# Two-layer decoder trunk on one core: the layers' boundary regrouped over PSUM banks, second value transposes moved by nine products, last head's subtraction ahead of a copy

## The chip, the core and the metric

One NeuronCore of a Trainium2 chip runs the whole kernel. The metric is the device time of one execution in microseconds. The engines are named as in the profile: PE is TensorE (matrix products; transposes are products with an identity), DVE is VectorE, ACT is ScalarE, POOL is GpSimd and SP is SyncE, which issues the DMAs.

## What is computed

The reference, cut to what matters here:

```python
h = x                                                    # 1024 tokens x 1024 channels, fp32
h = h + gated_deltanet_branch(rmsnorm(h, norm_w[0]), ...)   # layer 0, 8 heads; ends with o @ w_out
u = rmsnorm(h, norm_w[1])                                # layer 1 starts here
proj = u @ w_in                                          # q, k, v, gate: 1024 x 4096
# for each head, with keys s < query t only:
z = q @ k.T * scale
tail = cumsum from the right of log_sigmoid(-z), without its own term
A = exp(log_sigmoid(z) + tail)
o = (A @ v) * silu(gate)
h = h + o @ w_out
out = rmsnorm(h, final_norm_w)
```

## The kernel before, in words

Everything is kept transposed (channels on partitions), in eight blocks of 128 channels; a row of tokens is two halves of 512. Each fp32 operand is split into a rounded upper part ("hi", made by ACT) and the rest ("lo", made by DVE or POOL by a subtraction), and one product of 128x512 is three matmuls: hi·hi, lo·hi, hi·lo. Every engine has its order written out by hand in one function; semaphores join them.

**The boundary.** Layer 0 ends with 16 short groups (`last_group`, L560, 6 matmuls each) in the PSUM banks 0, 1, 2, 4, 6, 7 in turn. DVE adds each to the residual x (`add_output`, L1879; the semaphore `proj_taken` counts them), ACT scales x by the norm's weight and rounds it (`input_hi`, L1256), and DVE or POOL makes the lo parts (`input_lo`, L1702 and L1706 on DVE, L1188 on POOL). Layer 1's input projection works on pairs of weight blocks with a Strassen-like scheme of seven half-size groups, named p1 to p7, of 12 matmuls each (`pair_products`, L698; order p1, p6, p2, p7, p5, p4, p3). It needs sums and differences of input blocks: `sums_t` makes three for each j of 0 to 3 (used by p7, p6, p4; DVE L1725, L1729, L1732), `difference_t1` makes the one for p5 (DVE L1713). The first pair (q and k of head 0) is not done that way but in four ordinary groups of 24 matmuls (`plain_products`, L671, groups g = 0 to 3, banks 0 and 1 in turn). Between them stand `late_squares` (L2534), the sums of squares for the norm; its last matmul (L2536) lets ACT compute the inverse rms (L1282, L1284).

Factors of weights are numbered f: `factor_hi(f)` (ACT L624) and `factor_lo(f)` (POOL L640); f = 0 to 3 serve the plain groups, f = 4 is the weight of p1 of the first pair in the scheme, f = 5 of its p6. The semaphore `s_lo` counts `factor_lo`, and a group waits for its own. ACT copies a finished plain group out of PSUM by `take_plain` (L1538), and DVE then scales q and k of head 0 and splits them (L2113 to L2121) for the first scores (PE L2559).

**A head of layer 1** (`attend(h, follow)`) has eight steps s, from the longest block of queries to the shortest. Heads 0 to 6 mix in the projection of the next head (`fill.to(n)`: up to n matmuls of it); head 7 (`follow` false) mixes in the first output products. In a step PE does scores (L2559) of step s + 2, transposes the weights `stick` of step s in two parts of up to four blocks (`transpose_a(h, s, 0)` and `(h, s, 1)`, L2572) into bank 6, and weighs the values. In step 0 it also transposes the values in two halves into bank 7 (`transpose_v`, L2598); the second half waits until DVE took the first (`scale_v`, L2134). DVE does the softplus sum (L2147), the scan (L2154), the subtraction (`exponent`, L2161), and copies the transposed weights out (`copy_aT`, L2169); ACT exponentiates (L1603). Scores of step s + 3 overwrite the bank from which `exponent` of step s + 1 reads, so they wait for it.

Of the kernel before, what the change touches and what calls it, by code (L numbers as in the profile page):

```python
# [78 lines left out]
FIRST_FILL = (12,) + (6,) * (H - 1)  # L79

# [28 lines left out]
def build(nc, x, norm_w, a_w_in, a_conv_w, a_a_log, a_dt_bias, a_o_norm, a_w_out,  # L109
# [15 lines left out]
    with ExitStack() as ctx:  # L125
# [511 lines left out]
        def factor_lo(f):  # L637
# [10 lines left out]
        LO_POOL = [(name, j) for name in ("p5", "p7", "p4") for j in range(KB // 2)]  # L648
# [3 lines left out]
        T_ORDER = [("p5", j) for j in range(HALF_KB)] + [(name, j) for j in range(HALF_KB) for name in ("p7", "p6", "p4")]  # L652
        HI_ORDER = [(name, j) for name in ("p1", "p2") for j in range(HALF_KB)] + \
            [("b12", 0)] + [(name, j + (name == "b12")) for j in range(HALF_KB - 1) for name in ("b12", "p5")] + \
            [("p5", HALF_KB - 1)] + [("p3", j) for j in range(HALF_KB)] + \
            [(name, j) for j in range(HALF_KB) for name in ("p6", "p7")] + [("p4", j) for j in range(HALF_KB)]

        def plain_products(first, last):

            for m in range(first, last):  # L660
                g, k, part = m // MMS, m % MMS // 3, m % 3
                name = (("p1", "p2"), ("b12", "p3"))[g // 2][k // HALF_KB]
                if k == 0 and part == 0:
                    PE.wait_ge(s_lo, 2 * (g % 2) + 2)
                    if g < 2:
                        PE.wait_ge(proj_taken, LAST_GROUP + 2 * KB - 3 + g)
                    else:
                        PE.wait_ge(pair_act, g - 1)
                if part == 0:
                    PE.wait_ge(ub_lo_dve, LO_DVE.index((name, k % HALF_KB)) + 1)  # L670
                mm = PE.matmul(psum[:, g % 2], ring((w_hi, w_hi, w_lo)[part], 2 * (g % 2) + k // HALF_KB)[:, k % HALF_KB],  # L671
                               right(*((u_hi, t_hi), (u_lo, t_lo), (u_hi, t_hi))[part], name, k % HALF_KB),
                               start=k == 0 and part == 0, stop=k == KB - 1 and part == 2)
                if k == KB - 1 and part == 2:
                    mm.then_inc(pair_ready, 1)

        def pair_products(p, first, last):

            for m in range(first, last):
                g, j, part = m // GROUP, m % GROUP // 3, m % 3  # L680
                name, f = ORDER[g], first_of(p) + g
                if j == 0 and part == 0:
                    PE.wait_ge(s_lo, f + 1)

                    if name in ("p2", "p5"):
                        PE.wait_ge(pair_act, 2 * p + (3 if name == "p2" else 4))
                    elif name in ("p7", "p4", "p3"):
                        PE.wait_ge(pair_dve, 5 * p - 5 + {"p7": 1, "p4": 2, "p3": 3}[name])
                    elif p > 1:
                        PE.wait_ge(pair_dve, 5 * p - 5 - (1 if name == "p1" else 0))  # L690
                    else:
                        PE.wait_ge(pair_act, 3 if name == "p1" else 4)
# [354 lines left out]
        def _(pool):  # L1047
# [149 lines left out]
            factor_sums(1)  # L1197
            input_lo("p5")
            input_lo("p7")
# [31 lines left out]
        def _(act):  # L1231
# [273 lines left out]
            for i in range(2 * KB):  # L1505
# [11 lines left out]
                elif cb < HALF_KB:  # L1517
                    scaled_b12(cb)
                    input_hi("b12", cb)
                    if cb > 0:  # L1520
                        input_hi("p5", cb - 1)
                elif cb == HALF_KB:
                    input_hi("p5", HALF_KB - 1)
                    input_hi("p3", 0)
                else:
                    input_hi("p3", cb - HALF_KB)
# [8 lines left out]
            def take_plain(g):  # L1535

                act.wait_ge(pair_ready, g + 1)
                A.activation(b_raw[:, g % 2, half_range(g // 2)], psum[:, g % 2], ACT.Copy).then_inc(pair_act, 1)  # L1538
# [35 lines left out]
            sums_hi(2)  # L1574
            sums_hi(3)
            take_plain(2)
# [113 lines left out]
        def _(dve):  # L1690
# [19 lines left out]
            def difference_t1(j):  # L1710
                dve.wait_ge(b12_done, j + 1)
                dve.wait_ge(col_done, 1)
                V.scalar_tensor_tensor(out=right(o_raw, t_raw, "p5", j), in0=xT(j)[:, half_range(0)],  # L1713
                                       scalar=minus_col[:, j:j + 1], in1=b12[:, j], op0=ALU.mult, op1=ALU.add
                                       ).then_inc(t_made, 1)

            def sums_t(j):
# [4 lines left out]
                n = HALF_KB + 3 * j  # L1722
# [364 lines left out]
            for i in range(2):  # L2087
# [3 lines left out]
            V.tensor_scalar(minus_col[:, :], cols[:, NORM_COL + KB:NORM_COL + KB + HALF_KB], -1.0, None, ALU.mult  # L2091
                            ).then_inc(col_done, 1)
            for i in range(2, 2 * KB):
# [3 lines left out]
                if KB < i <= KB + HALF_KB:  # L2097
                    input_lo("b12", i - KB - 1)
                    difference_t1(i - KB - 1)
# [3 lines left out]
            for j in range(HALF_KB):  # L2103
                sums_t(j)
                if j > 0:
                    input_lo("p6", j - 1)
            input_lo("p6", HALF_KB - 1)
# [79 lines left out]
            def attend(h, follow):  # L2187
# [8 lines left out]
                if not follow:  # L2196
                    for s in range(NC):
# [121 lines left out]
        def _(pe):  # L2319
# [282 lines left out]
            def attend(h, follow):  # L2602
                fill = Fill(None if not follow else lambda m: project(h + 1, m, m + 1), 1)
                for s in range(NC):
# [94 lines left out]
```

## Time and profile before

| | |
|---|---|
| median of 3 runs | 1309.57 us (1309.38 to 1310.67) |
| the profiled execution, own time | 1308.67 us |
| its span in the trace | 1306.7 us |
| mean granted PE clock | 0.995 |
| layer 1's boundary (last `last_group` to first p1) | about 698 to 736 us |
| heads 0 to 6, a period of 59.4 us | about 761 to 1178 us |
| head 7 | about 1178 to 1224 us |

All times of the trace count from the span's start; 2.0 us of the execution lie outside the span. An engine's idle time costs something only where the chain to the end runs through it.

### The profile page before, as it was taken

Reading aid. Unit: us, or ns where it says so; the run is one execution under the profiler, and the core shown is the slowest. Engines: PE = TensorE matmul, PEld = TensorE weight load, DVE = VectorE, ACT = ScalarE, POOL = GpSimd, SP = SyncE. Lnnn points to the kernel's source line nnn. Section 1 sums busy time; section 2 is a strip of 40 time slices with the busy share of each in tenths; the row PEclk is TensorE's granted clock in tenths of the full one; section 3 lists DMA queues with packets and bytes.
Section 4 is the critical chain, followed back from the end, with each engine's and each line's share of the span. In section 5 each row is a group of like instructions: output and inputs, shape, how many; then the busy total and the mean of one; then the engine's idle time right before and its main releaser. Section 6 shows DMA issues by size and latency. Waiting matters only on the chain.

```text
span 1306.7 us, 18255 instructions
## 1 busy us (share of the span) xinstructions
PE 1257.5 (96%) x6701; PEld 1047.9 (80%) x6701; DVE 947.2 (72%) x1749; ACT 704.8 (54%) x1185; POOL 587.8 (45%) x380
## 2 busy tenths in 40 slices
PE   6998999999999999999997999999999999998997
PEld 5777788888888888878886778888888888886786
DVE  5587888888788888883349768787877777786313
ACT  6354456464656364643336665666665666665203
POOL 6533353443434333432128685656647375622400
PEclk9999999999999999999998999999999999999999
DMA  7311111201111110234225021211111111228503
GB/s 189 87 35 31 33 49 34 61 21 49 49 49 49 49 49 25 65 130 147 72 56 181 6 59 30 75 49 49 50 49 49 49 49 49 81 61 278 178 1 129
DMA packets 106858, 91.42 MB, mean 70 GB/s; under 512 B 3105, under 2 KB 92306, under 8 KB 106770
## 3 DMA queue, kind: packets, MB, share of 16 engines
q1 hardware_dynamic: 106770, 90.25, 22.9%
q8 instruction: 54, 0.88, 0.3%
q14 instruction: 34, 0.28, 0.1%
HBM read 66.65 MB, written 23.59 MB: 69 GB/s over the span
## 4 chain that ended last, share of the span: by engine, by line
PE 73%; DVE 13%; ACT 6%; issue 3%; POOL 3%; DMA 1%; DVEq 0%; SPq 0%; ACTq 0%; POOLq 0%
PE psum L532 23%; PE psum L698 19%; PE psum L712 5%; PE psum L2585 5%; DVE late L1839 3%; PE psum L2559 3%; PE psum L2572 2%; PE psum L2469 2%; PE psum L671 2%; DVE late L1836 2%; PE psum L2490 2%; DVE stick L2154 1%; PE psum L2500 1%; ACT late L1357 1%; PE psum L2423 1%
## 5 line engine op out<-in xcount | busy, mean ns | idle before, releaser
L532 PE MATMUL psum<-u_hi,w_hi 128*128 128x512 f32 x640 | 260.0, 406 | 4.2 <-DVE u_lo L1693 1.7
L532 PE MATMUL psum<-u_hi,w_lo 128*128 128x512 f32 x640 | 258.6, 404 | 0.0
L532 PE MATMUL psum<-u_lo,w_hi 128*128 128x512 f32 x640 | 257.3, 402 | 0.0
L499 POOL TENSOR_TENSOR w_lo<-w_raw,w_hi 128x1024 fp32r<-128x1024 f32 (+1 forms) x45 | 107.8, 2394 | 249.9 <-ACT w_hi L494 237.7
L532 PEld LDWEIGHTS psum<-u_hi,w_hi 128*128 128x128 f32 x640 | 120.9, 189 | 29.1 <-issue 4.2
L532 PEld LDWEIGHTS psum<-u_hi,w_lo 128*128 128x128 f32 x640 | 120.8, 189 | 23.4 <-issue 1.7
L532 PEld LDWEIGHTS psum<-u_lo,w_hi 128*128 128x128 f32 x640 | 121.1, 189 | 20.8 <-issue 0.5
L1839 DVE SCALAR_TENSOR_TENSOR late<-raw,cols,late 128x1024 f32<-128x1024 f32 x72 | 120.3, 1671 | 1.8
L640 POOL TENSOR_TENSOR w_lo<-w_raw_b,w_hi 128x512 fp32r<-128x512 f32 x40 | 58.3, 1459 | 110.9 <-ACT w_hi L624 110.9
L2154 DVE TENSOR_TENSOR_SCAN stick<-soft 128x1024 f32<-128x1024 f32 (+3 forms) x64 | 104.1, 1627 | 0.2
L698 PE MATMUL psum<-u_hi,w_hi 128*128 128x512 f32 x240 | 95.9, 399 | 0.5
L698 PE MATMUL psum<-u_lo,w_hi 128*128 128x512 f32 x240 | 95.6, 398 | 0.0
L698 PE MATMUL psum<-u_hi,w_lo 128*128 128x512 f32 x240 | 95.2, 397 | 0.0
L494 ACT ACTIVATE w_hi<-w_raw 128x1024 fp32r<-128x1024 f32 (+1 forms) x45 | 46.0, 1023 | 85.3 <-PE psum L532 84.8
L1410 ACT ACTIVATE v_new<-psum 128x128 f32<-128x128 f32 x64 | 17.6, 275 | 132.3 <-PE psum L2408 132.0
L1136 POOL TENSOR_TENSOR Lb<-dec,level 128x256 f32<-128x256 f32 x48 | 68.2, 1441 | 43.9 <-PE psum L2490 43.9
L1608 ACT ACTIVATE soft<-psum 128x1024 f32<-128x1024 f32 (+3 forms) x64 | 41.5, 649 | 81.9 <-DVE psum L2142 81.9
L1754 DVE TENSOR_TENSOR b_raw<-b_raw,psum 128x512 f32<-128x512 f32 x75 | 50.9, 679 | 37.3 <-PE psum L698 37.3
L2585 PE MATMUL psum<-aT,b_v 128*128 128x128 f32 x576 | 75.3, 276 | 0.0
L698 PE MATMUL psum<-t_hi,w_hi 128*128 128x512 f32 x180 | 73.4, 408 | 0.0
L698 PE MATMUL psum<-t_hi,w_lo 128*128 128x512 f32 x180 | 72.7, 404 | 0.0
L2585 PEld LDWEIGHTS psum<-aT,b_v 128*128 128x128 f32 x576 | 69.9, 192 | 2.4 <-issue 1.4
(308 smaller groups left out, 3200.8 us busy)
## 6 DMA issues: line engine op xcount, KB each, us to landing
w_raw<-in_a_w_in SPq DMA_DIRECT2D x33, 512.0 KB, 4.2
w_raw<-in_b_w_in SPq DMA_DIRECT2D x16, 512.0 KB, 5.5
w_raw_b<-in_b_w_in SPq DMA_DIRECT2D x16, 512.0 KB, 5.9
b_rows<-o_part SPq DMA_DIRECT2D x14, 512.0 KB, 3.8
o_rows<-o_part_a SPq DMA_DIRECT2D x12, 512.0 KB, 3.6
x_stage<-in_x SPq DMA_DIRECT2D x8, 512.0 KB, 7.4
out<-fin_o SPq DMA_DIRECT2D x8, 512.0 KB, 2.6
u_lo<-b_rows SPq DMA_DIRECT2D x7, 512.0 KB, 8.2
```

The source lines that it names most:

```text
L494: A.activation(hi_tiles(key), raw_tiles(key), ACT.Copy).then_inc(hi_done, 1)
L499: G.tensor_tensor(lo_tiles(key), raw_tiles(key), hi_tiles(key).bitcast(F32), ALU.subtract).then_inc(lo_done, 1)
L532: mm = PE.matmul(psum[:, half], (w_hi, w_hi, w_lo)[part][:, buffer(key), k], (u_hi, u_lo, u_hi)[part][:, k, half * HALF:(half + 1) * HALF] ...
L640: G.tensor_tensor(ring(w_lo, f), left(f), ring(w_hi, f).bitcast(F32), ALU.subtract).then_inc(s_lo, 1)
L698: mm = PE.matmul(pair_bank(p, name), ring((w_hi, w_hi, w_lo)[part], f)[:, j], right(*((u_hi, t_hi), (u_lo, t_lo), (u_hi, t_hi))[part], nam ...
L712: mm = PE.matmul(psum[:, tail_bank(g), 0:cols.stop - cols.start], (hi_tiles, hi_tiles, lo_tiles)[part](key)[:, k], (u_hi, u_lo, u_hi)[part ...
L1136: G.tensor_tensor(packed(masked(g), l), columns(half_of(dec, g), l, 0), mask.broadcast_to((P, 4, *mask.shape[2:])), ALU.mult).then_inc(lb_ ...
L1608: A.activation(soft[:, slot, 0:w], scored(s), ACT.Abs).then_inc(soft_done.handle, 1)
L1754: V.tensor_tensor(dst, so_far, pair_bank(p, name), ALU.add).then_inc(pair_dve, 1)
L1839: V.scalar_tensor_tensor(out=conv[:, s], in0=tap, scalar=by, in1=conv[:, s], op0=ALU.mult, op1=ALU.add).then_inc(convs.handle, 1)
L2154: V.tensor_tensor_scan(stick[:, slot, 0:w][:, ::-1], soft[:, slot, 0:w][:, ::-1], soft[:, slot, 0:w][:, ::-1], 0.0, ALU.add, ALU.bypass).t ...
L2585: mm = PE.matmul(psum[:, 7, t], b_v[:, blk, :], aT[:, s % 2, blk], start=blk == 0, stop=blk == qb)
```

## The change

Four things are done:

1. The plain groups get banks 5, 6, 7 and 5 instead of 0, 1, 0 and 1. Group 0 no longer waits for the additions of the last groups in bank 0 (it waits for an ACT operation that read bank 5 before), groups 1 and 2 wait for the additions of groups 10 and 11 of the 16, group 3 for the copy of group 0. Three plain groups are then done in a row, ahead of the first late squares, and group 3 between the two halves of the squares.
2. The differences for p5 leave the loop of additions on DVE. They come after the sums, formed from p6's sum (`difference_t1` reads `t_raw` of p6 now); the small `minus_col` operation goes. ACT's rounding of p5's input moves behind the eight of p6 and p7, ahead of `factor_hi(4)`, and on POOL p5's four lo parts come after p7's, in both cases ahead of `factor_lo(4)`. ACT's `take_plain(2)` goes one place forward.
3. `transpose_v(h, 1)` comes nine projection matmuls after `transpose_v(h, 0)`: before it was 0 (head 0) or 6 (heads 1 to 6).
4. In head 7, `exponent` stands ahead of `copy_aT(h, s, 1)`.

```diff
-        LO_POOL = [(name, j) for name in ("p5", "p7", "p4") for j in range(KB // 2)]
+        LO_POOL = [(name, j) for name in ("p7", "p5", "p4") for j in range(KB // 2)]
...
+        PLAIN_BANKS = (5, 6, 7, 5)
...
                     PE.wait_ge(s_lo, 2 * (g % 2) + 2)
-                    if g < 2:
-                        PE.wait_ge(proj_taken, LAST_GROUP + 2 * KB - 3 + g)
+                    if g == 0:
+                        oln_done.wait(PE, H - 1, 2)
+                    elif g < 3:
+                        PE.wait_ge(proj_taken, LAST_GROUP + 2 * KB - 6 + g)
                     else:
-                        PE.wait_ge(pair_act, g - 1)
+                        PE.wait_ge(pair_act, 1)
...
             def difference_t1(j):
-                dve.wait_ge(b12_done, j + 1)
-                dve.wait_ge(col_done, 1)
-                V.scalar_tensor_tensor(out=right(o_raw, t_raw, "p5", j), in0=xT(j)[:, half_range(0)],
-                                       scalar=minus_col[:, j:j + 1], in1=b12[:, j], op0=ALU.mult, op1=ALU.add
-                                       ).then_inc(t_made, 1)
+                high_col = NORM_COL + KB + HALF_KB + j
+                dve.wait_ge(t_made, T_ORDER.index(("p6", j)) + 1)
+                V.scalar_tensor_tensor(out=right(o_raw, t_raw, "p5", j), in0=xT(HALF_KB + j)[:, half_range(1)],
+                                       scalar=cols[:, high_col:high_col + 1], in1=right(o_raw, t_raw, "p6", j),
+                                       op0=ALU.mult, op1=ALU.subtract).then_inc(t_made, 1)
...
                 if KB < i <= KB + HALF_KB:
                     input_lo("b12", i - KB - 1)
-                    difference_t1(i - KB - 1)
...
             for j in range(HALF_KB):
                 sums_t(j)
                 if j > 0:
+                    difference_t1(j - 1)
                     input_lo("p6", j - 1)
+            difference_t1(HALF_KB - 1)
             input_lo("p6", HALF_KB - 1)
...
                             scan(h, s + 1)
+                            exponent(h, s + 1)
                         copy_aT(h, s, 1)
-                        if 1 <= s < NC - 1:
-                            exponent(h, s + 1)
...
-            plain_products(0, 2 * MMS)
+            plain_products(0, 3 * MMS)
             late_squares(0, HALF_KB)
-            plain_products(2 * MMS, 3 * MMS)
+            plain_products(3 * MMS, 4 * MMS)
             late_squares(HALF_KB, KB)
-            plain_products(3 * MMS, 4 * MMS)
             pair_products(1, 0, 2 * GROUP)
...
+                    if s == 0:
+                        fill.to(FIRST_FILL[h] + BETWEEN_HALVES)
+                        transpose_v(h, 1)
                     fill.to(middle)
-                    if s == 0:
-                        transpose_v(h, 1)
                     transpose_a(h, s, 1)
```

What stands on ACT between the second late squares and the inverse rms, first before, then of the change (`t_hi<-t_raw` is the rounding of p6 and p7, `u_hi<-o_raw` of p5, `b_raw<-psum` is `take_plain(2)`, `w_hi` are `factor_hi(4)` and `(5)`, `rsb` the rms; lines below L620 are shifted by up to five in the changed file):

```order
L1273 ACTIVATE sq<-late 128x512 x3
L1256 ACTIVATE t_hi<-t_raw 128x512 x4
L1538 ACTIVATE b_raw<-psum 128x512
L624 ACTIVATE w_hi<-w_raw_b 128x512
L624 ACTIVATE w_hi<-w_sum 128x512
L1282 ACTIVATE rsb<-psum,eps_d 128x1024
```

```order
L1278 ACTIVATE sq<-late 128x512 x3
L1261 ACTIVATE t_hi<-t_raw 128x512 x2
L1538 ACTIVATE b_raw<-psum 128x512
L1261 ACTIVATE t_hi<-t_raw 128x512 x2
L1261 ACTIVATE u_hi<-o_raw 128x512 x4
L625 ACTIVATE w_hi<-w_raw_b 128x512
L625 ACTIVATE w_hi<-w_sum 128x512
L1287 ACTIVATE rsb<-psum,eps_d 128x1024
```

Four roundings that stood in the loop of additions now stand directly ahead of `factor_hi(4)`. On POOL, at the same place (`w_sum` and `w_raw_b` at the top are the sums of weights, `w_lo<-w_raw_b` at the bottom is `factor_lo(4)`), before and of the change:

```order
L635 TENSOR_TENSOR w_raw_b<-w_raw_b 128x512
L1188 TENSOR_TENSOR u_lo<-o_raw,u_hi 128x512 x4
L1188 TENSOR_TENSOR t_lo<-t_raw,t_hi 128x512 x4
L640 TENSOR_TENSOR w_lo<-w_raw_b,w_hi 128x512
L640 TENSOR_TENSOR w_lo<-w_sum,w_hi 128x512
```

```order
L636 TENSOR_TENSOR w_raw_b<-w_raw_b 128x512
L1193 TENSOR_TENSOR t_lo<-t_raw,t_hi 128x512 x4
L1193 TENSOR_TENSOR u_lo<-o_raw,u_hi 128x512 x4
L641 TENSOR_TENSOR w_lo<-w_raw_b,w_hi 128x512
L641 TENSOR_TENSOR w_lo<-w_sum,w_hi 128x512
```

The four lo parts of p5 change places with those of p7 and stand directly ahead of `factor_lo(4)`. On DVE in head 7, steps 1 and 2, before and of the change:

```order
L2154 SCALAR_TENSOR_TENSOR stick<-soft 128x768
L2169 COPY aT<-psum 128x384
L2161 TENSOR_TENSOR stick<-psum,stick 128x768
L2142 TENSOR_TENSOR psum<-psum,causal 128x128
L2169 COPY aT<-psum 128x512
```

```order
L2155 SCALAR_TENSOR_TENSOR stick<-soft 128x768
L2162 TENSOR_TENSOR stick<-psum,stick 128x768
L2170 COPY aT<-psum 128x384
L2143 TENSOR_TENSOR psum<-psum,causal 128x128
L2170 COPY aT<-psum 128x512
```

The subtraction stands directly behind the scan (listed there as the first row), and the copy of the second transposes behind both.

## Rows read from the trace of the kernel before

**Rows 1.** The page, busy time by engine: us (share of the span) x instructions

```profile
PE 1257.5 (96%) x6701; PEld 1047.9 (80%) x6701; DVE 947.2 (72%) x1749; ACT 704.8 (54%) x1185; POOL 587.8 (45%) x380
```

**Rows 2.** PE's waits, whole span: us in total, times, longest us

```profile
PE psum L671 <- issue: 5.7, 1, 5.7
...
PE psum L2559 <- DVE stick L2161: 3.7, 3, 1.5
...
PE psum L2598 <- DVE b_v L2134: 3.1, 7, 1.5
...
PE psum L2559 <- DVE q_lo L2121: 0.5, 1, 0.5
```

**Rows 3.** Timeline, PE, boundary: start, us, engine line op, [idle before]

```profile
697.88 0.40 PE L560 MATMUL psum<-u_hi,w_lo 128*128 128x512 f32 x1
704.01 0.77 PE L671 MATMUL psum<-u_hi,w_hi 128*128 128x512 f32 x1 [5.74 <-issue]
...
709.27 0.39 PE L671 MATMUL psum<-u_hi,w_hi 128*128 128x512 f32 x1
...
736.32 0.39 PE L698 MATMUL psum<-u_hi,w_hi 128*128 128x512 f32 x1
```

**Rows 4.** Windows: length, PE, PEld, DVE, ACT, POOL busy, PEclk, DMA share, GB/s

```profile
108.50:111.90 3.40, 3.30 (x14) 3.04 (x14) 3.37 (x5) 1.76 (x7) 1.18 (x1) 0.50 0.62 154
702.40:709.30 6.90, 5.29 (x13) 4.17 (x14) 5.58 (x7) 3.83 (x8) 6.50 (x5) 0.51 0.38 152
```

**Rows 5.** Timeline, PE: the operation ahead of the first of those windows

```profile
108.14 1.23 PE L2434 MATMUL psum<-ident,inv_first 128*128 128x128 f32 x4 [2.69 <-ACT inv_first L1454]
```

**Rows 6.** Timeline, DVE, boundary

```profile
697.83 1.75 DVE L1713 SCALAR_TENSOR_TENSOR o_raw<-home,minus_col,o_row 128x512 f32<-128x512 f32 x1
...
700.71 0.74 DVE L1713 SCALAR_TENSOR_TENSOR o_raw<-home,minus_col,o_row 128x512 f32<-128x512 f32 x1
...
703.24 0.68 DVE L1879 TENSOR_TENSOR home<-psum,home 128x512 f32<-128x512 f32 x1
704.47 1.75 DVE L1702 TENSOR_TENSOR t_lo<-o_row,t_hi 128x512 fp32r<-128x512 f32 x1 [0.56 <-ACT t_hi L1256]
706.15 1.76 DVE L1713 SCALAR_TENSOR_TENSOR o_raw<-home,minus_col,o_row 128x512 f32<-128x512 f32 x1
...
715.90 1.78 DVE L1725 SCALAR_TENSOR_TENSOR t_raw<-home,cols,o_row 128x512 f32<-128x512 f32 x1
```

**Rows 7.** Timeline, POOL, boundary

```profile
696.08 2.95 POOL L640 TENSOR_TENSOR w_lo<-w_raw,w_hi 128x512 fp32r<-128x512 f32 x2
...
710.27 6.87 POOL L1188 TENSOR_TENSOR u_lo<-o_raw,u_hi 128x512 fp32r<-128x512 f32 x4
...
730.62 1.29 POOL L1188 TENSOR_TENSOR t_lo<-t_raw,t_hi 128x512 fp32r<-128x512 f32 x1 [2.60 <-ACT t_hi L1256]
731.87 1.74 POOL L640 TENSOR_TENSOR w_lo<-w_raw_b,w_hi 128x512 fp32r<-128x512 f32 x1
...
746.28 5.02 POOL L1188 TENSOR_TENSOR t_lo<-o_row,t_hi 128x512 fp32r<-128x512 f32 x4
```

**Rows 8.** Timeline, ACT: the last rounding of p6 and p7

```profile
729.39 1.15 ACT L1256 ACTIVATE t_hi<-t_raw 128x512 fp32r<-128x512 f32 x2 [2.71 <-DVE t_raw L1729]
```

**Rows 9.** Timeline, PE, second value transposes of heads 0 and 1

```profile
767.25 0.66 PE L2598 MATMUL psum<-ident,b_raw 128*128 128x128 f32 x4 [1.55 <-DVE b_v L2134]
...
826.62 0.66 PE L2598 MATMUL psum<-ident,b_raw 128*128 128x128 f32 x4 [0.25 <-DVE b_v L2134]
```

**Rows 10.** Timeline, head 7: DVE and ACT in step 1, PE in steps 2 to 4

```profile
1190.31 0.56 DVE L2169 COPY aT<-psum 128x384 f32<-128x384 f32 x1 [1.23 <-PE psum L2572]
...
1191.76 0.85 ACT L1603 ACTIVATE stick<-stick 128x768 f32<-128x768 f32 x1 [0.38 <-DVE stick L2161]
...
1191.79 0.51 PE L2559 MATMUL psum<-k_hi,q_hi 128*128 128x512 f32 x1 [1.51 <-DVE stick L2161]
...
1199.12 0.45 PE L2559 MATMUL psum<-k_hi,q_hi 128*128 128x384 f32 x1 [1.25 <-DVE stick L2161]
...
1205.72 0.39 PE L2559 MATMUL psum<-k_hi,q_hi 128*128 128x256 f32 x1 [0.98 <-DVE stick L2161]
```

More of the change, by code:

```diff
@@ L79 @@
 FIRST_FILL = (12,) + (6,) * (H - 1)
+BETWEEN_HALVES = 9
 ORDER = ("p1", "p6", "p2", "p7", "p5", "p4", "p3")
@@ L647, in build @@
         LO_DVE = [(name, j) for name in ("p1", "p2", "b12", "p3", "p6") for j in range(KB // 2)]
-        LO_POOL = [(name, j) for name in ("p5", "p7", "p4") for j in range(KB // 2)]
+        LO_POOL = [(name, j) for name in ("p7", "p5", "p4") for j in range(KB // 2)]
         HALF_KB = KB // 2
[L652 to L656, printed above, removed]
+        T_ORDER = [(name, j - (name == "p5")) for j in range(HALF_KB + 1) for name in ("p7", "p6", "p4", "p5")
+                   if 0 <= j - (name == "p5") < HALF_KB]
+        HI_ORDER = [(name, j) for name in ("p1", "p2", "b12", "p3") for j in range(HALF_KB)] + \
+            [(name, j) for j in range(HALF_KB) for name in ("p6", "p7")] + \
+            [(name, j) for name in ("p5", "p4") for j in range(HALF_KB)]
+        PLAIN_BANKS = (5, 6, 7, 5)
         def plain_products(first, last):
@@ L664, in plain_products @@
                     PE.wait_ge(s_lo, 2 * (g % 2) + 2)
-                    if g < 2:
-                        PE.wait_ge(proj_taken, LAST_GROUP + 2 * KB - 3 + g)
+                    if g == 0:
+                        oln_done.wait(PE, H - 1, 2)
+                    elif g < 3:
+                        PE.wait_ge(proj_taken, LAST_GROUP + 2 * KB - 6 + g)
                     else:
-                        PE.wait_ge(pair_act, g - 1)
+                        PE.wait_ge(pair_act, 1)
                 if part == 0:
                     PE.wait_ge(ub_lo_dve, LO_DVE.index((name, k % HALF_KB)) + 1)
-                mm = PE.matmul(psum[:, g % 2], ring((w_hi, w_hi, w_lo)[part], 2 * (g % 2) + k // HALF_KB)[:, k % HALF_KB],
+                mm = PE.matmul(psum[:, PLAIN_BANKS[g]], ring((w_hi, w_hi, w_lo)[part], 2 * (g % 2) + k // HALF_KB)[:, k % HALF_KB],
                                right(*((u_hi, t_hi), (u_lo, t_lo), (u_hi, t_hi))[part], name, k % HALF_KB),
@@ L691, in pair_products @@
                     else:
-                        PE.wait_ge(pair_act, 3 if name == "p1" else 4)
+                        PE.wait_ge(proj_taken, LAST_GROUP + 2 * KB - 4 + (2 if name == "p6" else 1))
                 if p == 1 and part == 0:
@@ L1197, in _ @@
             factor_sums(1)
+            input_lo("p7")
             input_lo("p5")
-            input_lo("p7")
             for f in range(4, 9):
@@ L1519, in _ @@
                     input_hi("b12", cb)
[L1520 to L1524, printed above, removed]
                 else:
@@ L1537, in take_plain @@
                 act.wait_ge(pair_ready, g + 1)
-                A.activation(b_raw[:, g % 2, half_range(g // 2)], psum[:, g % 2], ACT.Copy).then_inc(pair_act, 1)
+                A.activation(b_raw[:, g % 2, half_range(g // 2)], psum[:, PLAIN_BANKS[g]], ACT.Copy).then_inc(pair_act, 1)
             def take_pair(p, name):
@@ L1574, in _ @@
             sums_hi(2)
+            take_plain(2)
             sums_hi(3)
-            take_plain(2)
+            for j in range(HALF_KB):
+                input_hi("p5", j)
             factor_hi(4)
@@ L1721, in sums_t @@
                 t3, t2, t4 = right(o_raw, t_raw, "p7", j), right(o_raw, t_raw, "p6", j), b12[:, j]
-                n = HALF_KB + 3 * j
+                n = T_ORDER.index(("p7", j))
                 dve.wait_ge(b12_done, j + 1)
@@ L2090, in _ @@
             late_lo(H - 1, 1, 4)
-            V.tensor_scalar(minus_col[:, :], cols[:, NORM_COL + KB:NORM_COL + KB + HALF_KB], -1.0, None, ALU.mult
-                            ).then_inc(col_done, 1)
             for i in range(2, 2 * KB):
```

## The prediction

> **What bounds the kernel now.** I read the page first: PE is busy for 96% of the span, the next engine (DVE) for 72% [rows 1]. So a change that removes no matmul, as this one, can only win what PE idles or runs slow. PE's waits show how much that is at the places touched [rows 2]: 5.7 us before the first plain group, 3.7 us before scores of head 7 (three times, until DVE subtracted), 3.1 us before the second value transposes (seven heads), 0.5 us before the first scores. The timeline shows a cost that the list of waits hides: the granted clock is 0.51 from 702.4 to 709.3 us [rows 4], the lower level of 1.2 GHz, after PE had stood idle for 5.74 us; from 704.01 to 709.27 there are 12 matmuls [rows 3], 5.26 us for what takes 12 x 0.227 = 2.7 us afterwards. So the first gap costs 5.7 + 2.5 us. All in all 13.0 + 2.5 = 15.5 us are in reach: more than 1%, and the question is how much of it turns up again elsewhere.
>
> **Part 1, the plain groups' start.** Group 0 starts at 704.01, right behind the addition of group 12 at 703.24 + 0.68 [rows 3, 6]: that is the wait the new banks drop. What it needs next is `factor_lo(1)`, done at 696.08 + 2.95 = 699.03 [rows 7], so it starts at 699.1 after an idle time of about 0.8 us instead of 5.74, too short for the clock to fall (PE waited 1.55 us at 767 without a slow stretch behind it [rows 9]). Groups 1 and 2 wait for additions 10 and 11, long done by 704. Group 3's copy and the p3 inputs come in time, because DVE has less to do (part 2). From the start of group 0 to the start of p1 there are 736.32 - 704.01 = 32.3 us [rows 3], without the slow excess 29.8. PE is thus free for p1 at 699.1 + 29.8 = 728.9, 7.4 us ahead of before.
>
> **Part 2, what p1 then waits for.** p1 needs `factor_lo(4)`. It ended at 731.87 + 1.74 = 733.6 before [rows 7], 2.7 us ahead of its use; that slack is gone, and the change puts more work in front of it. DVE: four differences leave the loop of additions: 1.75 + 0.74 + 0.74 + 1.76 us, the two short ones alike [rows 6], 5.0 us together, and with the waits for ACT that they prolong (0.56 us at 704.47) and the collisions with POOL about 6. So the sums begin at about 715.9 - 6 = 709.9. They took 13.5 us up to the last that p6 and p7 need (ACT rounds them from 729.39 on [rows 8]); now two of the four differences stand among them (2 x 0.75), but two collisions with POOL less; I keep 13.5. ACT rounds at 723.4 and POOL's last p7 part ends 2.5 us later, as before (730.62 + 1.29 against 729.39), at 725.9. Then come the four p5 parts. Their price has two ends: 5.02 us where POOL is rarely disturbed, 6.87 where DVE works beside it [rows 7]. I take 5.9, for DVE has two or three operations left: 731.8. `factor_lo(4)` takes 1.74 again: 733.5, and p1 starts at 733.6.
>
> One rule is weighed here. DVE operations on two SBUF tensors take 0.74 us alone and 1.75 us when POOL is at work [rows 6], while additions from PSUM stay at 0.68. The Trainium skill says why ("SBUF — State Buffer", Who interferes with whom): the port pair shared by VectorE and GpSimd is an exclusive lock for a whole instruction. The trace agrees, and by that rule each of the four p5 parts may be held up by one DVE operation, which makes the upper end, 6.87 us, the right one, and p1 1 us later.
>
> So PE idles 733.6 - 728.9 = 4.7 us in front of p1, nearly the gap that part 1 closed. The clock: after 2.69 us of idle [rows 5] it was 0.50 for 3.4 us of work, a loss of 1.7; after 5.74 us it cost 2.5 [rows 3, 4]. For 4.7 us I take 2.1, ends 1.7 and 2.5, nought if it does not fall.
>
> The Trainium skill's "TensorE: Matmul & The Clock Gate", Terms, prices a slow stretch at its time times one minus the rate, here half of it. By that 6.9 us would cost 3.4; as 1.6 of them were idle, the trace's 2.5 agrees with it.
>
> Behind p1, the first scores no longer wait for DVE's q and k (0.5 us): they hang on `take_plain(3)`, which came at the end of group 3 (736.3) and comes now behind the last squares (728.9) and ACT's two operations of the inverse rms, some 5 us earlier, while PE is less than 1 us ahead. Sum at the boundary: 736.32 - 733.6 = 2.7, less 2.1, plus 0.5: **1.1 us**.
>
> **Part 3, value transposes.** The waits are 1.55 us in head 0 and 0.25 us in head 1, alike in 2 to 6 [rows 9], 3.1 in total [rows 2]. Nine matmuls last 2.1 us, against none in head 0 and 1.4 us in the others, so all seven waits are covered (head 0: 1.55 < 2.1; others 0.25 < 0.7). Nothing is queued behind that suffers: the second weight transposes come at most 0.5 us later, and DVE has its subtraction in front of copying them. **3.1 us**.
>
> **Part 4, head 7.** PE's waits of 1.51, 1.25 and 0.98 us end with L2161, which waited behind a copy for PE's own transposes (DVE idle 1.23 us at 1190.31) although the scan was done [rows 10]. With the subtraction in front, all three vanish. What is late next: the transposes behind the scores need ACT's exponential. In step 2 ACT had idled for only 0.38 us before it (it loads tables for the silu), so of 1.51 only 0.38 is won. In the other two steps ACT is idle. 0.4 + 1.25 + 0.98 = **2.6 us**.
>
> **Sum.** 1.1 + 3.1 + 2.6 = 6.8 us. The profiled execution took 1308.67 us, so 1301.9; the median of the runs is 0.9 higher: 1302.8 us.
>
> **Rivals.**
> (a) The boundary pays more: p5's parts are made while POOL idles between those of p7, or PE's clock does not fall. The second is worth 2.1: 1300.7. The first speaks against the written order of POOL, in which p5 cannot pass. If p1 did not wait at all, 7.4 + 0.5 + 3.1 + 2.6 = 13.6: 1296.0.
> (b) The boundary pays nothing, since POOL is disturbed at every operation (p1 1 us later, 2.5 for the clock): 1304.3. For it: the rule above.
> (c) Slower: DVE does not come forward, for instance as its additions hang on ACT or DMA instead, and the p5 parts are simply added to the chain: 731.9 + 1.5 (two differences) + 6.9 + 1.74 = 742.0, 5.7 us later than before, 2.5 for the clock already in before's time and here again, so 5.7 + 2.5 - 0.5 = 7.7 lost, 5.7 won in the heads: 1311.6. It decides once the sums start at 714 or later. Against it: of DVE's time from 697 to 716 only waits such as the 0.56 us at 704.47 belong to others [rows 6].
> (d) Only one of the head parts works, because an engine other than the one named ends the wait (a release is inferred): 1305.4 to 1305.9; with (b) 1307.
>
> **Numbers.** Forecast 0.52, 1301.5 to 1304; (a) 0.20, 1296 to 1301; (b) and (d) together 0.23, 1304 to 1308, of which 0.13 lies below 1307.0; (c) 0.05. A measurement tells about 0.2% (2.6 us) from no change, so faster means below 1307.0: 0.52 + 0.20 + 0.13 = 0.85. Range 1298.5 to 1306.5.
>
> **What would show it.** The first plain matmul at about 699 and full clock behind it; a wait of 4 to 5 us in front of p1's first matmul, ended by POOL's `factor_lo(4)`, and a slow stretch behind it; no wait before the second value transposes; in head 7 no wait of PE for the subtraction, but one of about 1 us for ACT's exponential in step 2. I am wrong if p1 starts before 731 or after 736.

## The result and the profile after

| | before | after |
|---|---|---|
| median | 1309.47 us (4 runs, 1309.19 to 1310.67) | 1298.55 us (4 runs, 1297.98 to 1298.68) |
| ratio, 95% interval | | 0.9914 (0.9897 to 0.9931) |
| the same once more, on another chip | 1308.68 us (15 runs) | 1298.05 us (5 runs), 0.9920 (0.9906 to 0.9933) |
| span of the profiled execution | 1306.7 us | 1296.8 us |

The change is faster by 10 to 11 us, where 6.8 were forecast; the forecast ratio would have been 1302.8 / 1309.57 = 0.995, outside the interval. The median lies at the very end of the stated range, which began at 1298.5. The direction was right and the size was not.

The page of the kernel after, busy time by engine: PE has 3.5 us less of it than in [rows 1] for the same 6701 matmuls. A change that removed only idle time would leave it as it was, so something was also won in stretches that the profile calls busy.

```profile
PE 1254.0 (97%) x6701; PEld 1047.2 (81%) x6701; DVE 949.4 (73%) x1748; ACT 705.7 (54%) x1185; POOL 587.0 (45%) x380
```

PE's waits of the kernel after, against [rows 2]: none before the second value transposes, none for the subtraction, none for `q_lo`; new are 4.1 us before p1 and 1.2 us for ACT's exponential, and 0.8 us stay before the first plain group.

```profile
PE psum L703 <- POOL w_lo L641: 4.1, 1, 4.1
...
PE psum L2571 <- ACT stick L1605: 1.2, 1, 1.2
...
PE psum L676 <- POOL w_lo L641: 0.8, 1, 0.8
```

PE's timeline of the kernel after, at the places of [rows 3]: group 0 at 699.21 behind 0.82 us of idle, with full clock at once (0.34 us to the second matmul, then 0.23 us from start to start); p1 at 733.36 behind 4.12 us, and then 0.43 us from start to start.

```profile
699.21 0.50 PE L676 MATMUL psum<-u_hi,w_hi 128*128 128x512 f32 x1 [0.82 <-POOL w_lo L641]
699.55 0.40 PE L676 MATMUL psum<-u_lo,w_hi 128*128 128x512 f32 x1
699.78 0.39 PE L676 MATMUL psum<-u_hi,w_lo 128*128 128x512 f32 x1
...
733.36 0.80 PE L703 MATMUL psum<-u_hi,w_hi 128*128 128x512 f32 x1 [4.12 <-POOL w_lo L641]
733.95 0.63 PE L703 MATMUL psum<-u_lo,w_hi 128*128 128x512 f32 x1
734.38 0.63 PE L703 MATMUL psum<-u_hi,w_lo 128*128 128x512 f32 x1
...
738.55 0.40 PE L703 MATMUL psum<-t_hi,w_hi 128*128 128x512 f32 x1
```

POOL's timeline of the kernel after, for [rows 7]: p7's last part, the four p5 parts in 6.29 us, and `factor_lo(4)` directly behind them.

```profile
724.50 1.33 POOL L1193 TENSOR_TENSOR t_lo<-t_raw,t_hi 128x512 fp32r<-128x512 f32 x1 [1.81 <-ACT t_hi L1261]
725.78 6.29 POOL L1193 TENSOR_TENSOR u_lo<-o_raw,u_hi 128x512 fp32r<-128x512 f32 x4
732.04 1.26 POOL L641 TENSOR_TENSOR w_lo<-w_raw_b,w_hi 128x512 fp32r<-128x512 f32 x1
```

DVE's first sum, at 715.90 in [rows 6], now stands here; 709.9 was forecast.

```profile
709.57 0.74 DVE L1727 SCALAR_TENSOR_TENSOR t_raw<-home,cols,o_row 128x512 f32<-128x512 f32 x1
```

PE runs the same matmuls in both kernels, so the surest comparison is where the same matmul starts in the two traces. The last `last_group` starts 0.1 us later in the kernel after, the token transposes of the rms 1.26 us earlier, the first value transposes of head 1 3.19, those of head 7 6.95, the tail 9.96 us. By stage:

| stage | forecast | from the starts |
|---|---|---|
| boundary | 1.1 | 1.3 |
| head 0 | 1.55 | 1.9 |
| heads 1 to 6 | 6 x 0.25 = 1.5 | 6 x 0.63 = 3.8 |
| head 7 | 2.6 | 3.0 |
| sum | 6.8 | 10.0 |

Where are 2.3 us more in six heads, if only 0.25 us of idle stood in each? Head 1 of both kernels shows it. PE's timeline of before: the operation in the gap is the one of 826.62 with [0.25] in [rows 9].

```profile
825.97 0.40 PE L698 MATMUL psum<-u_hi,w_lo 128*128 128x512 f32 x1
...
827.22 0.66 PE L2572 MATMUL psum<-ident,stick 128*128 128x128 f32 x4
827.63 0.48 PE L698 MATMUL psum<-t_hi,w_hi 128*128 128x512 f32 x1
```

And of after:

```profile
823.49 0.40 PE L703 MATMUL psum<-t_hi,w_lo 128*128 128x512 f32 x1
823.72 0.60 PE L2597 MATMUL psum<-ident,b_raw 128*128 128x128 f32 x4
824.16 0.60 PE L2571 MATMUL psum<-ident,stick 128*128 128x128 f32 x4
824.51 0.48 PE L703 MATMUL psum<-t_hi,w_hi 128*128 128x512 f32 x1
```

A product is listed with 0.40 us, but the next one starts 0.23 us behind it: the two overlap. Before, the transposes started 826.62 - 825.97 = 0.65 us behind the last product, now 0.23: 0.42 us, of which the list calls only the part behind the modelled end (0.25) idle. Then the value transposes took 0.60 us to the next start instead of 0.44, and the weight transposes 0.41 instead of 0.35. 0.42 + 0.16 + 0.06 = 0.64 us. Theory 1 was that a wait costs more than its listed idle time; the rival, that the heads had won the rest through something else in the change.

What the 0.64 us are made of stands in the rows of PEld, the loads of weights that go ahead of the matmuls. PEld's timeline of before, then DVE's at the same place:

```profile
825.74 0.19 PEld L698 LDWEIGHTS psum<-u_hi,w_lo 128*128 128x128 f32 x1
826.62 0.42 PEld L2598 LDWEIGHTS psum<-ident,b_raw 128*128 128x128 f32 x4 [0.69 <-DVE b_v L2134]
827.22 0.42 PEld L2572 LDWEIGHTS psum<-ident,stick 128*128 128x128 f32 x4 [0.18 <-DVE aT L2169]
```

```profile
825.91 0.66 DVE L2134 TENSOR_TENSOR b_v<-psum,rs_tok 128x512 f32<-128x512 f32 x1
826.49 0.68 DVE L2169 COPY aT<-psum 128x512 f32<-128x512 f32 x1
```

And PEld's of after:

```profile
823.49 0.59 PEld L2597 LDWEIGHTS psum<-ident,b_raw 128*128 128x128 f32 x4
824.05 0.47 PEld L2571 LDWEIGHTS psum<-ident,stick 128*128 128x128 f32 x4
```

There are two waits here, and PE's list shows one. The load for the value transposes starts 0.05 us behind the end of `scale_v` (825.91 + 0.66), and the load for the weight transposes 0.05 us behind the end of `copy_aT(h, 0, 0)` (826.49 + 0.68), which empties bank 6 for them; DVE does the one right behind the other. In the kernel after, the first load stands 0.23 us ahead of its matmul (823.49 and 823.72); in the kernel before, the two start together. So the 0.64 us are: 0.25 us listed as idle; **the restart**, which is the 0.17 us by which the matmul ahead no longer overlaps and 0.06 us in each of the two groups, whose first load nothing hides; and 0.10 us of **the second wait**, for `copy_aT`. It is the same in all of heads 1 to 6 of before: 0.05 us from each end on DVE to the load.

On the 0.17 us the Trainium skill says ("TensorE: Matmul & The Clock Gate", Part 2, Step-by-step) that the draining of one matmul overlaps the filling of the next, and one that stands alone pays for both. The Trainium skill also says that the end the profiler gives for TensorE is estimated ("Perfetto Trace Analysis", Tensor Engine Instruction). The rows above agree: 0.40 us listed, 0.23 us apart.

### The profile page after: what moved, and what is told of

It is laid out like the page before. It is cut to its first block, busy times and chain, and to the rows that moved or that the text cites. A ratio compares the mean times of both kernels' runs of the same rounds, so it can differ in the third digit from the quotient of the medians.

```text
span 1296.8 us, 18249 instructions
## 1 busy us (share of the span) xinstructions
PE 1254.0 (97%) x6701; PEld 1047.2 (81%) x6701; DVE 949.4 (73%) x1748; ACT 705.7 (54%) x1185; POOL 587.0 (45%) x380
## 4 chain that ended last, share of the span: by engine, by line
PE 74%; DVE 13%; ACT 7%; issue 3%; DMA 1%; POOL 1%; SPq 0%; DVEq 0%; ACTq 0%
PE psum L533 22%; PE psum L703 22%; PE psum L717 5%; PE psum L2584 5%; PE psum L2558 4%; DVE late L1841 4%; PE psum L2571 2%; PE psum L2469 2%; DVE late L1838 2%; PE psum L2490 1%; ACT late L1362 1%; DVE dec L2008 1%; PE psum L2423 1%; PE psum L2500 1%; PE psum L2408 1%
## 5 line engine op out<-in xcount | busy, mean ns | idle before, releaser
L2155 DVE TENSOR_TENSOR_SCAN stick<-soft 128x1024 f32<-128x1024 f32 (+3 forms) x64 | 107.5, 1680 | 0.2
```

The lines of the kernel that those rows point to most:

```text
L2155: V.tensor_tensor_scan(stick[:, slot, 0:w][:, ::-1], soft[:, slot, 0:w][:, ::-1], soft[:, slot, 0:w][:, ::-1], 0.0, ALU.add, ALU.bypass).t ...
```

## Experiments

### values: part 3 alone

```diff
                     if s == 0:
+                        fill.to(FIRST_FILL[h] + BETWEEN_HALVES)
+                        transpose_v(h, 1)
+                    fill.to(middle)
-                    fill.to(middle)
-                    if s == 0:
-                        transpose_v(h, 1)
```

> The kernel before with part 3 alone. Theory 1 (a wait of PE costs more than its idle time in the list, because the matmul ahead no longer overlaps with the one behind): 2.0 us in head 0 and 0.63 us in each of the heads 1 to 6, as the starts of the transposes in the two profiles differ, so 5.8 us: span 1300.9. Rival (the list of waits is the whole price, and the rest of what the heads won in the full change comes from an interaction with the other parts): 3.1 us, span 1303.6, and a period of 59.1 us per head rather than 58.75.

Measured: 1302.58 us against 1308.50 (18 runs of the kernel before), ratio 0.9954 (0.9937 to 0.9971), span 1300.6. That is 5.9 us from part 3 alone, with a period of 58.76 us per head (heads 1 to 6) instead of 59.38. The rival falls: nothing else in the change was needed. That these products cover both waits, the one for `scale_v` and the one for `copy_aT`, is part of the gain.

### values8, values7, values12: how many products cover the loss

The same with 8, 7 or 12 products in heads 1 to 6; head 0 keeps nine. Each of the three was run once, so the periods within a run are compared and not the times. For example:

```diff
-                        fill.to(FIRST_FILL[h] + BETWEEN_HALVES)
+                        fill.to(FIRST_FILL[h] + (BETWEEN_HALVES if h == 0 else 7))
```

> As the run before, but with eight products instead of nine between the value transposes of heads 1 to 6 (head 0 keeps nine). Theory 1a (one loss of 0.63 us per head, of which each further product of 0.233 us covers its own length, beyond the six that were there): two more products cover 0.47, 0.17 us stay lost in each head, span 1.0 us over that of nine products, and no or hardly any wait in the list. Theory 1b (the overlap is a fixed price of some 0.37 us that is due when PE waits at all): the idle time of 0.25 us is covered, so nothing is lost and the span is that of nine products. Rival (the list is the whole price): also that of nine products, but at 1303.6.

> Seven products between the value transposes of heads 1 to 6 (head 0 keeps nine). Theory 1a (one loss of 0.63 us, each product beyond the sixth covers 0.23): 0.40 us stay lost in each of six heads, span 2.4 us over that of nine products. Theory 1b (fixed price of some 0.37 us when PE waits at all): the idle time left is 0.02 us; 0.39 per head and the same span if PE still waits, nothing if it does not. The list as the whole price: 0.02 x 6 = 0.1 us over nine products.

> Part 3 alone with twelve products in heads 1 to 6. Theory 1 (one loss of 0.63 us per head, wholly covered by nine products in all): the period stays at 58.75 us per head and the span at 1300.6 to 1301.2. Rival (each further product still wins something, so that the loss was larger than 0.63 us): the period falls below 58.7 us. Rival (the second transposes come too late for what follows them): it rises.

Period per head, from the first value transposes of head 1 to those of head 6, divided by five:

| products between | 6 (before) | 7 | 8 | 9 | 12 |
|---|---|---|---|---|---|
| period, us | 59.38 | 59.15 | 58.90 | 58.76 | 58.75 |
| over nine, us | 0.62 | 0.39 | 0.14 | | -0.01 |

Each product won its own length (0.23, 0.25 us) until the whole loss was gone, and then nothing. So it is one loss of 0.62 us in each head (1a), not a fixed price due only when PE is shown as waiting (1b), and not 0.25 us. Seven products are the telling case. PE's timeline of values7, head 1:

```profile
824.29 0.40 PE L699 MATMUL psum<-t_hi,w_hi 128*128 128x512 f32 x1
824.71 0.66 PE L2599 MATMUL psum<-ident,b_raw 128*128 128x128 f32 x4
825.31 0.66 PE L2573 MATMUL psum<-ident,stick 128*128 128x128 f32 x4
825.72 0.48 PE L699 MATMUL psum<-t_lo,w_hi 128*128 128x512 f32 x1
```

No bracket stands there, PE is "busy" but for 0.02 us (0.04 at most in the other heads), and yet 0.42 - 0.23 = 0.19 us are lost in front of the transposes and 0.22 us in and behind them, 0.4 us in each head. PE waits all the same; PEld's timeline of values7 shows both waits, 0.05 us behind DVE's two operations as before:

```profile
824.71 0.42 PEld L2599 LDWEIGHTS psum<-ident,b_raw 128*128 128x128 f32 x4 [0.46 <-DVE b_v L2135]
825.30 0.42 PEld L2573 LDWEIGHTS psum<-ident,stick 128*128 128x128 f32 x4 [0.18 <-DVE aT L2170]
```

With eight (PE's timeline of values8) the value transposes start on time, 0.23 us behind the product, and what is left is the wait for `copy_aT` and the bare load behind it, 0.54 and 0.42 us instead of 0.44 and 0.35:

```profile
823.77 0.40 PE L699 MATMUL psum<-t_lo,w_hi 128*128 128x512 f32 x1
824.00 0.60 PE L2599 MATMUL psum<-ident,b_raw 128*128 128x128 f32 x4
824.54 0.66 PE L2573 MATMUL psum<-ident,stick 128*128 128x128 f32 x4
824.96 0.48 PE L699 MATMUL psum<-t_hi,w_lo 128*128 128x512 f32 x1
```

The total of values12 (span 1303.1) was not the 1300.6 to 1301.2 expected: its last `last_group` came at 699.6 us instead of 697.8 in values, in layer 0, which the edit does not touch. The starts tell the heads apart from that, the total does not.

### head7: part 4 alone

```diff
                         if 1 <= s < NC - 1:
                             softplus_sum(h, s + 1)
                             scan(h, s + 1)
+                            exponent(h, s + 1)
                         copy_aT(h, s, 1)
-                        if 1 <= s < NC - 1:
-                            exponent(h, s + 1)
```

> Part 4 alone. From the starts of the scores in the two profiles: 2.9 us, span 1303.8 (PE waits about 1.2 us for ACT's exponential in step 2 and for nothing else in steps 1 to 4). Rival (the list of waits, as forecast): 2.6 us, span 1304.1. Rival (an interaction: head 7 is only faster because its start is): under 2 us.

Measured: 1305.31 us against 1308.50, ratio 0.9973 (0.9963 to 0.9983), 3.2 us; span 1303.5. The waits of [rows 10] for the subtraction are gone, and in step 2 the transposes now wait for the exponential, as forecast. PE's timeline of head7:

```profile
1192.07 0.66 PE L2571 MATMUL psum<-ident,stick 128*128 128x128 f32 x4 [1.23 <-ACT stick L1603]
```

By the starts of head7 against before, the three waits that are gone were worth 1.66, 1.51 and 1.26 us, where the list had 1.51, 1.25 and 0.98: the restart once more, 0.15 to 0.28 us each. The wait for the exponential takes back 1.30 us (1.23 listed), two short ones later another 0.15 together, and 3.0 us are won.

### boundary and banks: part 1 with and without the moved differences

boundary is the changed kernel with parts 3 and 4 undone. banks keeps, besides, the differences in the loop of additions, and ACT's and POOL's order of p5:

```diff
-        LO_POOL = [(name, j) for name in ("p7", "p5", "p4") for j in range(KB // 2)]
+        LO_POOL = [(name, j) for name in ("p5", "p7", "p4") for j in range(KB // 2)]
...
                 if KB < i <= KB + HALF_KB:
                     input_lo("b12", i - KB - 1)
+                    difference_t1(i - KB - 1)
...
-            input_lo("p7")
             input_lo("p5")
+            input_lo("p7")
```

> The boundary's part of the change alone (banks and order of the plain groups, differences behind the additions); values and head 7 as before. Both theories: the starts of the matmuls in the two profiles differ by 1.3 to 1.4 us from the token transposes of the inverse rms on, so span 1305.3. If it gave 3 us or more, the clock does not fall behind p1 in every execution and my price for it would be wrong; if it gave nothing, the heads had been paying for it.

> The banks and the order of the plain groups alone; the differences for p5, ACT's roundings and POOL's lo parts stay where they were in the kernel before, and values and head 7 are as before. My theory: group 0 starts at 699.2 and p1 still waits for the weight factor that POOL makes behind its last p7 part, at 733.6, as before, which is the time at which it starts in the full change too (733.4 there). So the move of the differences is worth 0.3 us or less, and the span is 1305.3 to 1305.8. Rival (the differences' move is what brings p1 forward): p1 at 736 or later, idle for 7 us, and the span 1307 to 1309.

Measured: boundary 1306.45 us against 1308.50, ratio 0.9985 (0.9976 to 0.9994); banks 1306.55 against 1308.68, ratio 0.9984 (0.9975 to 0.9993). Both win 2.1 us. PE's timeline of banks, p1:

```profile
733.26 0.60 PE L703 MATMUL psum<-u_hi,w_hi 128*128 128x512 f32 x1 [3.28 <-POOL w_lo L641]
```

And POOL's of banks:

```profile
730.26 1.27 POOL L1193 TENSOR_TENSOR t_lo<-t_raw,t_hi 128x512 fp32r<-128x512 f32 x1 [2.60 <-ACT t_hi L1261]
731.49 1.72 POOL L641 TENSOR_TENSOR w_lo<-w_raw_b,w_hi 128x512 fp32r<-128x512 f32 x1
```

Counted from the last `last_group`, p1 starts after 35.8 us in banks and 35.4 us in boundary (38.4 before). So the moved differences bring p1 forward by 0.4 us, which the two medians, each known to about 1 us, cannot show: DVE is 6 us earlier with the sums, and POOL spends 6.29 us on the p5 parts that now stand in front of `factor_lo(4)`. The span of banks (1303.8) is lower than that of boundary (1304.4), but its profiled execution was the fastest of ten.

Boundary won 2.05 us by the medians, 0.7 more than expected. By the starts they lie in head 0: its period is 58.43 us instead of 59.27, and its wait before the second value transposes 0.74 us instead of 1.55. What came earlier is DVE's scan (L2154) ahead of `scale_v`: 3.07 us in before, where it starts 0.10 us behind a POOL operation of 1.29 us, and 2.03 in boundary, where POOL's operation is nearly over. So this part of the gain came by luck of timing, and nothing in the forecast stood for it. It fits that the parts alone give 2.05 + 5.9 + 3.2 = 11.2 us and the whole 10.6: that wait can be removed once.

### factors: the weight factors ahead of p5's inputs

From here on the changed kernel is altered. POOL and ACT get:

```diff
-            input_lo("p7")
-            input_lo("p5")
-            for f in range(4, 9):
+            input_lo("p7", 0, 3)
+            factor_lo(4)
+            input_lo("p7", 3, 4)
+            factor_lo(5)
+            factor_lo(6)
+            input_lo("p5")
+            for f in range(7, 9):
                 factor_lo(f)
...
             take_plain(2)
+            factor_hi(4)
             sums_hi(3)
+            factor_hi(5)
-            for j in range(HALF_KB):
+            for j in range(HALF_KB - 1):
                 input_hi("p5", j)
-            factor_hi(4)
-            factor_hi(5)
+            factor_hi(6)
+            input_hi("p5", HALF_KB - 1)
             inverse_rms(1)
             take_plain(3)
-            factor_hi(6)
             factor_hi(7)
```

> The changed kernel with the weight factors ahead of the inputs of p5: POOL makes factor 4 ahead of its last p7 part and factors 5 and 6 ahead of the p5 parts, ACT likewise. Theory (p1 waits for nothing but POOL's order): p1 starts at 729.0 instead of 733.4, the clock does not fall (2.5 us), and then the first scores wait for DVE's q_lo, which comes at about 739 instead of 742.3 because ACT gets to its copies earlier: scores at 739 instead of 744.1, so 4 to 5 us less than the changed kernel, 1293.5 to 1294.5. Rival (q_lo does not come forward, as DVE's and ACT's work behind the inverse rms stays where it is): scores at 742.5, a wait of some 5 us there, the clock falls behind it, and 0 to 1.5 us are won. Rival (p2 or p7 now waits for its own factor, as POOL is disturbed by DVE): 1 to 3 us of the gain are lost there.

> The changed kernel once more, beside the others: 1298.5, to have its ratio to the kernel before from one chip and to see whether the slow stretch behind p1 and the absence of one in layer 0 are there again.

Measured: factors 1296.39 us and the changed kernel 1298.05 us beside it, so 1.7 us better (the slowest of its four runs, 1297.04, is below the fastest of the other's five, 1297.67; ratios to before 0.9905, 0.9891 to 0.9918, and 0.9920); 4 to 5 were expected. p1 no longer waits at all. A new wait stands before p2, and behind it the clock is low again: from p2's start to the scores it takes 4.48 us instead of 2.76 in the kernel after. PE's timeline of factors:

```profile
728.26 1.02 PE L2541 MATMUL psum<-acc,ones 128*128 128x512 f32 x2
728.72 0.80 PE L703 MATMUL psum<-u_hi,w_hi 128*128 128x512 f32 x1
...
737.46 0.47 PE L703 MATMUL psum<-u_hi,w_hi 128*128 128x512 f32 x1 [2.59 <-issue]
```

The scores wait for nothing, so the first rival is right at best in its number (0 to 1.5 us), not in its mechanism. "issue" names no engine. `factor_lo(6)` was long done, so the second rival falls. What ended just then is ACT's copy of p1's bank, which p2 reuses. ACT's timeline of factors:

```profile
736.78 0.58 ACT L1556 ACTIVATE b_raw<-psum 128x512 f32<-128x512 f32 x1
```

### factors2, factors3, factors4: following the wait

factors2 puts that copy ahead of ACT's roundings of k and q:

```diff
-            input_hi("p5", HALF_KB - 1)
-            inverse_rms(1)
-            take_plain(3)
             factor_hi(7)
+            take_plain(3)
+            inverse_rms(1)
+            input_hi("p5", HALF_KB - 1)
             input_hi("p4", 0)
+            ended_pair(4)
             first_upper(0)
             input_hi("p4", 1)
-            ended_pair(4)
             first_upper(1)
```

factors3 adds p7's group ahead of the first scores on PE (`pair_products(1, 2 * GROUP, 4 * GROUP)` there), `factor_lo(7)` ahead of POOL's p5 parts, `ended_pair(5)` between DVE's `k_lo` and `q_lo`, and `ended_pair(6)` ahead of ACT's `softplus(0, 0)`. factors4 moves `ended_pair(5)` ahead of `k_lo` too, and `factor_lo(9)` ahead of POOL's p4 parts.

> The kernel of run factors, with ACT's copy of p1 out of its bank ahead of its roundings of k and q, and take_plain(3) ahead of the inverse rms. Theory (p2 waited 2.6 us in run factors for ACT's copy of p1, since both use one bank, and not for its weight factor, which was done at 729.5): p2 starts at 734.7 instead of 737.5; the first scores then wait for DVE's q_lo, which comes at 740.3 at the earliest, an idle time of some 2.6 us; scores at 740.4 if the clock did not matter before, 1.5 us less than in run factors, 1295.0. Rival (p2 waits for its weight factor or its inputs): p2 stays at 737.5 and the time at 1296.4.

> As factors2, and p7's group ahead of the first scores, with its weight factor ahead of POOL's p5 parts, its bank's addition ahead of DVE's q_lo and p2's copy ahead of ACT's softplus. Theory (the boundary is PE's own work once no order on another engine stands in the way): p1 at 728.7, p6 731.9, p2 734.7, p7 737.5, first scores 740.4 with no wait above 0.5 us and full clock all along; the token transposes of the rms at 741.8, 7.4 us earlier than in the changed kernel's second run, so 1298.05 - 7 = 1291. Rival (the softmax chain of block 0 becomes the bound: scores to subtraction took 14 us, and attend's first scores would come 1 to 2 us too early): 1 to 2 us are lost there, 1292.5. Rival (POOL, disturbed by DVE, is late with factor 7 or the p5 parts): a wait of 1 to 3 us before p7 or p5, the clock falls, 1294 to 1296.

> As factors3, with DVE's addition for p6's bank one place further forward (ahead of k_lo; p7 waited 1.5 us for it) and POOL's weight factor 9 ahead of the four p4 parts (PE waited 1.2 us for factors 9 and 10). Theory (these orders are all that is left between PE and its own work): p7 starts 2.8 us behind p2 instead of 4.4, the wait before p4 goes, 2 us and some restarts are won, 1294.2. Rival (POOL is by now the bound of the boundary: its p5 parts took 8.97 us beside DVE, and its last factor of this pair comes when it comes): the waits move to p4's parts or factor 10 and at most 0.5 us are won, 1296.2 to 1296.7.

Measured on one more chip: factors2 1297.34 us, ratio 0.9913 (0.9899 to 0.9928); factors3 1296.71, 0.9907 (0.9890 to 0.9923); factors4 1296.46, 0.9911 (0.9894 to 0.9928). None is better than factors by its ratio. The theory on p2 held: in factors2 it starts 2.8 us behind p6, without a wait. But the wait went on to the first scores, whose `q_lo` DVE finished when it did before. PE's timeline of factors2:

```profile
740.47 0.80 PE L2563 MATMUL psum<-k_hi,q_hi 128*128 128x512 f32 x1 [3.08 <-DVE q_lo L2127]
```

In factors3 it splits into four: three stand here, and 0.35 us more come before the second value transposes of head 0. PE's timeline:

```profile
739.85 0.47 PE L703 MATMUL psum<-t_hi,w_hi 128*128 128x512 f32 x1 [1.48 <-issue]
...
750.03 0.50 PE L703 MATMUL psum<-t_hi,w_hi 128*128 128x512 f32 x1 [1.20 <-POOL w_lo L641]
...
758.38 0.50 PE L703 MATMUL psum<-u_hi,w_hi 128*128 128x512 f32 x1 [0.28 <-POOL w_lo L641]
```

In factors4 the first of these is gone, 0.31 us for `q_lo` come in its place, and POOL's waits grow to 2.23 and 0.41 us. The longer one:

```profile
750.87 0.50 PE L703 MATMUL psum<-t_hi,w_hi 128*128 128x512 f32 x1 [2.23 <-POOL t_lo L1193]
```

POOL's timeline of factors3 says why:

```profile
733.55 8.97 POOL L1193 TENSOR_TENSOR u_lo<-o_raw,u_hi 128x512 fp32r<-128x512 f32 x4
```

Four parts of this size took 5.02 us undisturbed (those of p4, [rows 7]); the four of p5 took 6.29 in the changed kernel, 7.44 in factors, 8.42 in factors2 and 8.97 here, where DVE's long q and k operations run beside them; `scale_qk` and `k_lo` took 2.3 us each. That agrees with the Trainium skill's rule weighed in the prediction ("SBUF — State Buffer", Who interferes with whom), by which one of the two engines holds the shared ports for a whole instruction. Each order that freed PE sooner put POOL beside a busier DVE, and in factors3 and factors4 it is POOL that p4 waits for. The rival of factors4 was right.

## Why the prediction was right in sign and too small

- **Part 1, group 0 at 699.1 with full clock:** 699.21. Right.
- **Part 2, the sums at 709.9, POOL's last p7 part done at 725.9, p5 parts 5.9 us, p1 at 733.6, idle 4.7:** 709.57, 725.8, 6.29 us, 733.36, idle 4.12. The mechanism was right; that p1 came within 0.3 us was luck in part, for the p5 parts took 0.4 us more and `factor_lo(4)` 0.5 us less (1.26 against 1.74) than reckoned. The Trainium skill's rule, weighed there, would have put the p5 parts at 6.87 us; in this trace they lie between.
- **The clock, 2.1 us (ends 1.7 and 2.5):** p1's group takes 738.55 - 733.36 = 5.19 us instead of 2.72: 2.5 us, the upper end. In the second run of the same kernel it is 1.7 (below).
- **First scores, 0.5:** 0.77 us by the starts (p6's start gained 0.50, the first product behind the scores 1.27), listed 0.45. The boundary as a stage: 1.1 forecast, 1.3 measured.
- **Part 3, "3.1 us": the step that failed.** That all seven waits would be covered was right. Their price was taken from PE's list of waits, and the runs gave 5.9 us. In each of heads 1 to 6 the list leaves out 0.37 us: 0.28 of restart, and 0.1 of a second wait, for DVE's `copy_aT`, which the sentence that nothing is queued behind did not see. The argument on cover was unsafe for the same reason: nine products less six are 0.7 us, set against 0.25; the real loss was 0.62, so it was covered with 0.1 us to spare, which was luck.
- **Part 4, 2.6 us:** 3.0 to 3.2 us, the restart left out again, 0.4 + 1.4 + 1.2 us by the starts; the new wait in step 2 came as forecast, and 0.36 us were won there against 0.38.
- **The offset to the median, +0.9 us**, taken from three runs of before, was scatter: 18 and 15 further runs have medians of 1308.50 and 1308.68 us, what the profiled execution had (1308.67). Of the 4.3 us between 1302.8 and 1298.55, 3.2 are the difference of the stages (6.8 against 10.0, nearly all of it what PE's list leaves out), and about 1 is this.
- **Rivals.** (a) would have needed a gain at the boundary; the total fell below its 1300.7, but the boundary paid what the forecast said, so it was not its mechanism, though the median lies in its band (1296 to 1301). (b), (c) and (d) did not occur. Every sign that was named as proof of the steps came true (p1 lies between 731 and 736), and none of them asked what a wait costs.

## What to carry to other kernels

Price a wait of PE by starts, not by idle time: from the last start ahead of it to the first regular start behind it, less the usual distances. For short waits that occur in every head the part that PE's list leaves out can be larger than the idle time that it shows (0.37 against 0.25 us here), and it can be there when PE shows next to none. Ask for PEld's waits too: a load that starts together with its matmul, and right behind an operation of another engine, is a wait. In before that list has both:

```profile
PEld psum L2598 <- DVE b_v L2134: 5.9, 7, 1.8
...
PEld psum L2572 <- DVE aT L2169: 1.3, 7, 0.2
```

Its times are not prices either, for a load has some room before its matmul suffers: in values8 it came 0.18 us late and the value transposes were on time. And where an operation is moved off one engine's queue, look at what it now stands in front of on the other: here the moved differences gave 0.4 us at p1 and nothing that the medians show, and of four further orders the first won 1.7 us and the others only passed the wait from ACT to DVE and back to POOL.

## What the runs showed of the hardware

The slow clock behind one and the same gap is not the same each time. In after_again PE idles 4.11 us before p1, as in the first profile (4.12), but the granted clock is low for 3.4 us instead of 6.8, and p1's group takes 4.45 us instead of 5.19. Windows of the kernel after, and then of after_again:

```profile
731.60:738.40 6.80, 5.04 (x12) 3.98 (x13) 5.97 (x3) 3.86 (x7) 6.72 (x5) 0.50 0.00 0
```

```profile
733.70:737.10 3.40, 3.40 (x9) 2.61 (x9) 3.40 (x3) 1.84 (x3) 3.40 (x2) 0.50 0.00 0
```

And behind the gap of some 2.7 us in layer 0 [rows 4, 5], which no edit touched, ten of the fourteen profiles of this study have a slow stretch and four have none, the kernel after among them:

```profile
108.50:111.90 3.40, 3.30 (x23) 2.83 (x22) 3.37 (x5) 2.10 (x7) 1.86 (x2) 1.00 0.62 159
```

In that window 23 matmuls stand against 14 in [rows 4], and PE is 1.2 us ahead behind it; at 115 us it waits for ACT (`inv_first`) and the lead is 0.1 us again. So that slow stretch cost nothing, and the same granted clock cost 1.7 to 2.5 us at p1, where nothing behind it waits. What decides between the cases was not found.
